# The second layer's query and key pieces as 512-column products, evacuated by halves

## The chip, the cores and the metric

The kernel runs on one core of a Trainium2 chip. The time is the device time of one execution in microseconds, and the reference figure is the median of three runs.

## The reference

Two transformer blocks run one after the other on 256 tokens of width 1024, in fp32. The change is in the second block's attention. Cut to what matters:

```python
def split_heads(h, w_qkv):
    qkv = (h @ w_qkv).reshape(b, s, 3, N_HEADS, HEAD_DIM)   # 16 heads of 64
    ...
def chunk_relpos_attention(h, w_qkv, w_o, rel_bias):        # h = rms_norm(x)
    q, k, v = split_heads(h, w_qkv)
    ...
    sc = einsum('bhqd,bhkd->bhqk', q_blk, k) * scale + bias
    p = softmax(sc)
    outs.append(einsum('bhqk,bhkd->bhqd', p, v))
    return merge_heads(concatenate(outs)) @ w_o
```

`q` and `k` are transposed products of the weights' columns with the normalised input: for 128 columns of `w_qkv` (two heads) a result of 128 rows by 256 tokens.

## The kernel before, in words

Every engine has its own program, written out by hand; nothing reorders it. Semaphores are the only links, and each engine takes its instructions in the written order.

**Weights come in pieces** of 128x2048 numbers, in a ring of three slots. The queue of SP loads piece n into `raw`; ACT copies it into `w_hi`, rounded to the shorter format that the products take (`hi(n)`, L771); DVE subtracts that from `raw` and leaves the rest in `w_lo` (`lo(n)`, L1282). `hi(n)` waits until the product of piece n-3 is done (`piece_used`), the product of piece n waits for `lo(n)`.

**A product is three matmuls**, high weights by high input, high by low, low by high, into the same PSUM region. The input lies transposed in `h_both`: for each of eight blocks k, 256 high columns (`h_hi`) and behind them 256 low ones (`h_lo`).

**The stage of the change** makes eight pieces j = 0 to 7, queries and keys in turn: piece 2i holds the query columns of heads 4i to 4i+3, piece 2i+1 their key columns. A piece has two halves f of 128 columns, that is two pairs of heads p. Before, `stationary_slice` (L1950 to L1952 in the trace, through `product`) puts half f into columns 256f to 256f+255 of one bank, 6 or 7 by the parity of j, with 3 matmuls of 256 columns for each k: 24 for a half. DVE evacuates a whole piece by one multiplication (L1789) with the query scale and `r_row`, the token's normalisation, into `qT2` or `kT2`, and counts `evac_qk2`. PE waits for it two pieces later, when the bank's turn comes again.

**Attention runs between the pieces.** From piece 2 on, PE does after the first half `begin2(j-2)`: the scores of pair p = j-2 (`scores2`, L2655, into banks 2 and 3) and, for every second pair, the products with the values of two pairs (`pv2`, L2682 and L2684); after the second half `end2(j-2)`: the transposes of the probabilities of pair j-3 (`turn2`, L2666). DVE adds the bias and takes the maximum (`bias_max`, L1774, two per pair), later scales the probabilities (`normalise2`, L1721 and L1723). ACT takes the exponentials (`exp2`, L1134, two per pair) and copies the transposed probabilities out of PSUM (`copy_pt`, L1127, two per pair).

**Order of DVE in round j:** `bias_max` of both heads of pair j-2, the evacuation of piece j, `normalise2` of both heads, in rounds 5 and 7 the low part of a finished attention output (`mix_lo`, L1710), then `lo` of piece j+3. **Order of ACT in round j:** both `exp2` of pair j-2, both `copy_pt` of pair j-3, in rounds 5 and 7 `mix_hi` (L807), then `hi` of piece j+3.

**Behind piece 7** PE goes on with `begin2(6)` and `end2(6)`, a first column half of the output projection (`o2_cols`), `scores2(7)`, and then projection, values and transposes in turn.

Of the kernel before, what the change touches and what calls it, by code (L numbers as in the profile page):

```python
# [30 lines left out]
ALU = mybir.AluOpType  # L31
ACT = mybir.ActivationFunctionType
AX = mybir.AxisListType

P = 128
D = 1024
KB = D // P
S = 256
TB = S // P
PIECE = 2048  # L40
RING = 3
# [14 lines left out]
H2, HD2, CHUNK = 16, 64, 64  # L56
# [17 lines left out]
P_QK2 = P_V2 + 4  # L74
# [9 lines left out]
T_AB, T_AMIX, T_FFN0, T_C, T_LAT, T_CMIX, T_FFN1, T_2, T_2MIX, T_GLU = range(10)  # L84
# [51 lines left out]
def build(nc, d, out):  # L136

    ctx = ExitStack()
    with ctx:
# [3 lines left out]
        def sem(name):  # L143
            return ctx.enter_context(nc.semaphore(name))
# [4 lines left out]
        w_hi = sb("w_hi", [P, RING, PIECE], F32R)  # L149
        w_lo = sb("w_lo", [P, RING, PIECE], F32R)  # L150

        x = sb("x", [P, TB, D])
        xn = sb("xn", [P, TB, D])
        h_both = sb("h_both", [P, KB, 2, S], F32R)
        h_hi, h_lo = h_both[:, :, 0, :], h_both[:, :, 1, :]
# [14 lines left out]
        r_row = sb("r_row", [P, S])  # L170
# [105 lines left out]
        qT2 = c2(8, S)  # L276
        kT2 = c2(8, S)
# [4 lines left out]
        def probT_of(h):  # L282
# [17 lines left out]
        piece_used = sem("piece_used")  # L300
# [102 lines left out]
            [sem(f"{n}{i}") for i in range(2)]  # L403
            for n in ("scores", "maxed", "exped", "normed", "pturned", "pcopied", "pv")]
        evac_qk2 = sem("evac_qk2")
        evac_v2 = sem("evac_v2")
        bias_ready = sem("bias_ready")

# [70 lines left out]
        def bank(b, n=1):  # L479
            return psum[:, b:b + n, :].rearrange("p b c -> p (b c)")  # L480
# [785 lines left out]
        def _(dve):  # L1266
# [113 lines left out]
            for q in range(2):  # L1380
                ins = dve.tensor_tensor(gate_groups(q, gw_lo), gate_groups(q, None), gate_groups(q, gw_hi),
                                        ALU.subtract)
# [24 lines left out]
                                          op1=ALU.subtract))  # L1407
# [342 lines left out]
            for tb in range(TB):  # L1750
                rs_wait(f"fin{tb}")
                for half in range(2):
                    cs = slice(half * 512, (half + 1) * 512)
# [25 lines left out]
            def normalise2(h):  # L1779
                normalise(h, 1, psm2, pinv2, [prob2[:, h % 4, 0:P], prob2[:, h % 4, P:3 * P]])  # L1780

            for j in range(8):
                if j >= 2:
                    bias_max(2 * j - 4)
                    bias_max(2 * j - 3)

                dve.wait_ge(piece_used, P_QK2 + j + 1)
                dst = (kT2 if j % 2 else qT2)[:, 2 * (j // 2):2 * (j // 2) + 2, :]
                dve.scalar_tensor_tensor(out=dst, in0=bank(6 + j % 2).rearrange("p (b t) -> p b t", b=2),  # L1789
                                         scalar=1.0 if j % 2 else float(HD2) ** -0.5,  # L1790
                                         in1=r_row[:, :].unsqueeze(1).to_broadcast([P, 2, S]),
                                         op0=ALU.mult, op1=ALU.mult).then_inc(evac_qk2, 1)
                if j >= 2:
                    normalise2(2 * j - 4)
                    normalise2(2 * j - 3)
                if j in (5, 7):
                    mix_lo(T_2MIX, (j - 5) // 2, OUT2[(j - 5) // 2])
                if j < 7:
                    lo(P_QK2 + j + RING)
# [147 lines left out]
        def _(pe):  # L1947
# [68 lines left out]
            def stationary_slice(slot, t, b, i, between=None, first_use=False):  # L2016

                wh = w_hi[:, slot, :].rearrange("p (k c) -> p k c", k=KB)
                wl = w_lo[:, slot, :].rearrange("p (k c) -> p k c", k=KB)
                f = i // 2  # L2020
                for k in range((i % 2) * KB // 2, (i % 2 + 1) * KB // 2):
                    if first_use and f == 0 and k % 2 == 0:
                        h_wait(t, k)
                    ins = product(bank(b)[:, f * S:(f + 1) * S],
                                  (wh[:, k, f * P:(f + 1) * P], wl[:, k, f * P:(f + 1) * P]),
                                  h_block(k), k == 0, k == KB - 1)
                    if i == 3 and k == KB - 1:
                        ins.then_inc(piece_used, 1)
                    if between:
                        between(k)  # L2030

            def stationary(slot, t, b, first_use=False):
                for i in range(4):
                    stationary_slice(slot, t, b, i, first_use=first_use)

            def stationary_both(slot, b, half_done=None):

# [606 lines left out]

            def scores2(p):
                if p % 2 == 0:
                    pe.wait_ge(evac_qk2, p + 2)
                if p == 0:
                    pe.wait_ge(evac_v2, 4)
                else:  # L2650
                    pe.wait_ge(at_max[1], 2 * p)
                for qb, (c0, c1) in enumerate(((0, P), (P, 3 * P))):
                    for g in range(2):
                        rows = slice(HD2 * g, HD2 * (g + 1))
                        ins = pe.matmul(bank(2 + g)[:, c0:c1], qT2[rows, p, qb * P:(qb + 1) * P],  # L2655
                                        kT2[rows, p, 0:c1 - c0], start=True, stop=True)
                        if qb:
                            ins.then_inc(at_s[1], 1)
# [11 lines left out]
            def pv2(p):  # L2670

                if p % 2 == 0:
                    return
                pe.wait_ge(at_ptsb[1], 2 * p + 2)
                if p >= 4:
                    pe.wait_ge(evac_qk2, 7 + (p - 5) // 2)
                for pair in (p - 1, p):
                    c0 = (pair % 2) * S
                    heads = [(h, psum[HD2 * (h % 2):HD2 * (h % 2 + 1), OUT2[p // 2], c0:c0 + S])
                             for h in (2 * pair, 2 * pair + 1)]  # L2680
                    for h, out_h in heads:
                        pe.matmul(out_h, v2[:, 0, h * HD2:(h + 1) * HD2], probT_of(h)[:, 0:S], start=True, stop=False)  # L2682
                    for h, out_h in heads:
                        pe.matmul(out_h[:, P:S], v2[:, 1, h * HD2:(h + 1) * HD2], probT_of(h)[:, S:3 * P],  # L2684
                                  start=False, stop=True).then_inc(at_pv[1], 1)

            def begin2(p):

                if p < H2 // 2:
                    scores2(p)  # L2690
                if p >= 2:
                    pv2(p - 2)

            def end2(p):

                if 1 <= p <= H2 // 2:
                    turn2(p - 1)

            for j in range(8):
                split(P_QK2 + j)  # L2700
                if j >= 2:
                    pe.wait_ge(evac_qk2, j - 1)
                for i in range(4):
                    stationary_slice((P_QK2 + j) % RING, T_2, 6 + j % 2, i)
                    if j >= 2 and i == 1:
                        begin2(j - 2)
                    if j >= 2 and i == 3:
                        end2(j - 2)

            def o2_cols(j, tb, h):  # L2710
                return out_cols(mixed(T_2MIX, j), (P_O2 + j) % RING, tb, h, j == 0, j == 3)
# [153 lines left out]
```

## Time and profile before

| | us |
|---|---|
| median of 3 runs | 876.01 (875.19 to 876.16) |
| span of the profiled execution, first to last instruction | 874.4 |
| PE busy in it | 865.6 (99%) |
| DVE busy | 617.7 (71%) |
| ACT busy | 444.2 (51%) |
| stage of the eight pieces | 594.6 to 652.4 |

For the profiled execution the trace gives the span; the three timed runs lie 0.8 to 1.8 us above it. All times below count from the span's start. The granted TensorE clock is 1.00 in each of the stage's windows. PE is the matmul engine, PEld its weight loads, which lie beside matmuls. A matmul's length in a row holds its way through the array, and the next one starts earlier, so the pace is read from starts. The same is true of DVE and ACT: an operation's row can reach 0.1 us into the next one.

### The profile page before, as it was taken

To read this page: it belongs to the slowest core of one execution; us is meant where nothing else is said; L and a number is where in the kernel's file an instruction comes from. 1 tells how busy PE (TensorE), PEld (TensorE's weight loads), DVE (VectorE), ACT (ScalarE), POOL (GpSimd) and SP (SyncE) were. 2 spreads that over 40 slices of the span, in tenths; PEclk is the share of its full clock that TensorE was granted. 3 is DMA by queue.
4 is the path that set the end of the run, shared out by engine and by line. 5 is a ranking of instruction groups with operands and counts; after the bars stand their busy time and mean duration, and the time that the engine had idled before them with its cause. 6 is when DMAs were issued, how large, how long until landed. Compare 5 with 4: busy or idle time off the path is not lost.

```text
span 874.4 us, 12419 instructions
## 1 busy us (share of the span) xinstructions
PE 865.6 (99%) x4842; PEld 746.7 (85%) x4842; DVE 617.7 (71%) x783; ACT 444.2 (51%) x595; POOL 78.5 (9%) x115
## 2 busy tenths in 40 slices
PE   9999999999999999999999999999999999999997
PEld 8988888888888988778888888879987888888886
DVE  6899877766666678857666666675765876676675
ACT  5697553433333578745333333373555844434432
POOL 3474110000000020011000000020000200000000
PEclk9999999999999999999999999999999999999999
DMA  9665356565555362376655555537443456555541
GB/s 299 221 209 190 109 183 213 169 216 191 188 188 194 119 191 83 106 254 199 210 192 189 191 188 195 189 135 239 145 144 97 134 178 218 193 188 195 192 145 48
DMA packets 98393, 155.86 MB, mean 178 GB/s; under 512 B 4143, under 2 KB 73420, under 8 KB 98348
## 3 DMA queue, kind: packets, MB, share of 16 engines
q1 hardware_dynamic: 95644, 149.37, 51.0%
q0 software_dynamic: 1648, 5.80, 2.1%
q8 instruction: 30, 0.49, 0.2%
q10 hardware_dynamic: 1056, 0.07, 0.1%
q14 instruction: 15, 0.12, 0.0%
HBM read 153.62 MB, written 1.09 MB: 177 GB/s over the span
## 4 chain that ended last, share of the span: by engine, by line
PE 96%; DVE 1%; ACT 1%; DMA 1%; POOL 0%; issue 0%; SPq 0%; DVEq 0%; POOLq 0%; ACTq 0%
PE psum L2043 21%; PE psum L1950 17%; PE psum L1951 17%; PE psum L1952 17%; PE psum L2049 11%; PE psum L2544 1%; PE psum L2575 1%; PE psum L2655 1%; PE psum L1971 1%; PE psum L2221 1%; PE psum L2557 1%; PE psum L2318 1%; PE psum L2009 1%; PE psum L2014 1%; PE psum L2010 1%; PE psum L2666 1%
## 5 line engine op out<-in xcount | busy, mean ns | idle before, releaser
L1282 DVE TENSOR_TENSOR w_lo<-raw,w_hi 128x2048 fp32r<-128x2048 f32 (+3 forms) x116 | 259.6, 2248 | 87.3 <-ACT w_hi L771 44.6
L2043 PE MATMUL psum<-h_both,w_hi 128*128 128x512 f32 x800 | 190.0, 389 | 0.0
L2043 PEld LDWEIGHTS psum<-h_both,w_hi 128*128 128x128 f32 x800 | 149.3, 188 | 30.4
L771 ACT ACTIVATE w_hi<-raw 128x2048 fp32r<-128x2048 f32 (+2 forms) x71 | 129.5, 1836 | 37.7 <-PE psum L1952 31.9
L1950 PE MATMUL psum<-w_hi,g_hi 128*128 128x512 f32 x368 | 144.7, 393 | 0.0
L1951 PE MATMUL psum<-w_lo,g_hi 128*128 128x512 f32 x368 | 143.7, 391 | 0.0
L1952 PE MATMUL psum<-w_hi,g_lo 128*128 128x512 f32 x368 | 143.3, 389 | 0.0
L789 ACT ACTIVATE w_hi<-raw 128x2048 fp32r<-128x2048 f32 x66 | 125.8, 1911 | 23.9 <-PE psum L1952 23.9
L2049 PEld LDWEIGHTS psum<-h_both,w_lo 128*128 128x128 f32 x800 | 102.7, 191 | 4.0
L2049 PE MATMUL psum<-h_both,w_lo 128*128 128x256 f32 x800 | 103.9, 283 | 0.0
L964 ACT ACTIVATE g_hi<-g_mul 128x512 fp32r<-128x512 f32 x32 | 20.2, 633 | 162.7 <-DVE g_mul L1597 162.7
L1950 PE MATMUL psum<-w_hi,h_both 128*128 128x512 f32 (+1 forms) x202 | 82.1, 406 | 0.5 <-DVE w_lo L1282 0.5
L1952 PEld LDWEIGHTS psum<-w_hi,g_lo 128*128 128x128 f32 x368 | 69.1, 188 | 14.8
L1950 PEld LDWEIGHTS psum<-w_hi,g_hi 128*128 128x128 f32 x368 | 69.3, 188 | 13.5 <-issue 0.5
L1951 PEld LDWEIGHTS psum<-w_lo,g_hi 128*128 128x128 f32 x368 | 69.3, 188 | 12.5
L1952 PE MATMUL psum<-w_hi,h_both 128*128 128x512 f32 (+1 forms) x202 | 77.9, 386 | 0.0
L1951 PE MATMUL psum<-w_lo,h_both 128*128 128x512 f32 (+1 forms) x202 | 77.7, 384 | 0.0
L641 POOL TENSOR_SCALAR msq<-ssq 128x1 f32<-128x1 f32 (+1 forms) x22 | 15.5, 706 | 673.5 <-ACT junk L815 654.4
L1593 DVE TENSOR_REDUCE g_act<-psum 128x512 f32<-128x1024 f32 x30 | 36.7, 1223 | 31.7 <-PE psum L2049 31.7
L1297 DVE TENSOR_TENSOR w_lo<-raw,w_hi 128x2048 fp32r<-128x2048 f32 x18 | 40.7, 2289 | 21.7 <-ACT w_hi L789 21.7
L1950 PE MATMUL psum<-h_both,w_hi 128*128 128x256 f32 x176 | 50.7, 288 | 0.0
L1951 PE MATMUL psum<-h_both,w_hi 128*128 128x256 f32 x176 | 49.8, 283 | 0.0
(303 smaller groups left out, 1150.9 us busy)
## 6 DMA issues: line engine op xcount, KB each, us to landing
raw<-in_ffn_w SPq DMA_DIRECT2D x64, 1024.0 KB, 5.4
raw<-in_w_qkv SPq DMA_DIRECT2D x12, 1024.0 KB, 5.2
raw<-in_ab_w_in SPq DMA_DIRECT2D x11, 1024.0 KB, 6.1
raw<-in_w_gate SPq DMA_DIRECT2D x11, 1024.0 KB, 5.4
raw<-in_w_up SPq DMA_DIRECT2D x11, 1024.0 KB, 5.4
raw<-in_w_down SPq DMA_DIRECT2D x11, 1024.0 KB, 5.6
raw<-in_ab_w_out SPq DMA_DIRECT2D x4, 1024.0 KB, 5.0
raw<-in_c_w_out SPq DMA_DIRECT2D x4, 1024.0 KB, 6.4
```

The costliest lines, as they stand in the source:

```text
L641: step(pool.tensor_scalar(msq[:, c0:c0 + n], ssq[:, c0:c0 + n], 1.0 / w, EPS, ALU.mult, ALU.add))
L771: ins = act.activation(dst, src, ACT.Copy)
L789: act.activation(w_hi[:, slot, :], raw[:, slot, :], ACT.Copy).then_inc(hi_ready, 1)
L964: act.activation(g_hi[:, r, :], g_mul[:, r, :], ACT.Copy).then_inc(g_hi_ready, 1)
L1282: ins = dve.tensor_tensor(dst, src, high, ALU.subtract)
L1297: dve.tensor_tensor(w_lo[:, slot, :], raw[:, slot, :], w_hi[:, slot, :], ALU.subtract)\
L1593: ins = dve.tensor_reduce(g_act[:, r, :].rearrange("p (f t) -> p f t", f=2), sums_of(hidden_banks(c)), AX.X, ALU.add)
L1950: pe.matmul(dst, stat[0], mov[0], start=first, stop=False, skip_group_check=shared)
L1951: pe.matmul(dst, stat[0], mov[1], start=False, stop=False, skip_group_check=shared)
L1952: return pe.matmul(dst, stat[1], mov[0], start=False, stop=last, skip_group_check=shared)
L2043: pe.matmul(bank(b + f), wh[:, k, f * P:(f + 1) * P], h_both[:, k, :, :].rearrange("p u s -> p (u s)"), start=k == 0, stop=False, skip_gro ...
L2049: ins = pe.matmul(bank(b + f)[:, 0:S], wl[:, k, f * P:(f + 1) * P], h_hi[:, k, :], start=False, stop=k == KB - 1, skip_group_check=True)
```

## The change

Each half of a piece becomes a product of its own bank: half f always goes to bank 6+f. For each k one matmul of 512 columns takes the high weights with high and low input together (columns 0 to 255 of the bank get high by high, 256 to 511 high by low), and then eight matmuls of 256 columns add the low weights by the high input. The two column halves of the bank are then to be summed. DVE does that for each half apart: a sum over the pair of columns (a reduction out of PSUM, 512 to 256 columns, into the unused first columns of `xn`), and behind it, with a wait for its result, the multiplication into `qT2` or `kT2`. New semaphores are `qk2_half` (first half of a piece made) and `qk2_sum`; `evac_qk2` now counts halves. PE waits before half f of piece j for the evacuation of half f of piece j-1.

```diff
+            def qk2_out(j, f):
+                if f == 0:
+                    dve.wait_ge(qk2_half, j + 1)
+                else:
+                    dve.wait_ge(piece_used, P_QK2 + j + 1)
+                both = xn[:, 0, f * S:(f + 1) * S]
+                dve.tensor_reduce(both, bank(6 + f).rearrange("p (u t) -> p t u", u=2), AX.X, ALU.add).then_inc(qk2_sum, 1)
+                dve.wait_ge(qk2_sum, 2 * j + f + 1)
+                dve.scalar_tensor_tensor(out=(kT2 if j % 2 else qT2)[:, 2 * (j // 2) + f, :], in0=both,
+                                         scalar=1.0 if j % 2 else float(HD2) ** -0.5, in1=r_row[:, :],
+                                         op0=ALU.mult, op1=ALU.mult).then_inc(evac_qk2, 1)
             for j in range(8):
+                qk2_out(j, 0)
                 if j >= 2:
                     bias_max(2 * j - 4)
                     bias_max(2 * j - 3)
-                dve.wait_ge(piece_used, P_QK2 + j + 1)
-                dst = (kT2 if j % 2 else qT2)[:, 2 * (j // 2):2 * (j // 2) + 2, :]
-                dve.scalar_tensor_tensor(out=dst, in0=bank(6 + j % 2).rearrange("p (b t) -> p b t", b=2),
...
+                qk2_out(j, 1)
...
+            def stationary_half(slot, b, f):
...
+                for k in range(KB):
+                    pe.matmul(bank(b), wh[:, k, cs], h_both[:, k, :, :].rearrange("p u s -> p (u s)"),
+                              start=k == 0, stop=False, skip_group_check=True)
+                for k in range(KB):
+                    ins = pe.matmul(bank(b)[:, 0:S], wl[:, k, cs], h_hi[:, k, :],
+                                    start=False, stop=k == KB - 1, skip_group_check=True)
...
                 if p % 2 == 0:
-                    pe.wait_ge(evac_qk2, p + 2)
+                    pe.wait_ge(evac_qk2, 2 * (p + 2))
...
             for j in range(8):
                 split(P_QK2 + j)
-                if j >= 2:
-                    pe.wait_ge(evac_qk2, j - 1)
-                for i in range(4):
-                    stationary_slice((P_QK2 + j) % RING, T_2, 6 + j % 2, i)
-                    if j >= 2 and i == 1:
-                        begin2(j - 2)
-                    if j >= 2 and i == 3:
-                        end2(j - 2)
+                for f in range(2):
+                    if j >= 1:
+                        pe.wait_ge(evac_qk2, 2 * (j - 1) + f + 1)
+                    stationary_half((P_QK2 + j) % RING, 6 + f, f).then_inc(piece_used if f else qk2_half, 1)
+                    if j >= 2:
+                        if f == 0:
+                            begin2(j - 2)
+                        else:
+                            end2(j - 2)
```

On DVE, between round 2 and round 3, the kernel before has this (L1723 ends `normalise2`, L1282 is `lo`, L1774 `bias_max` of one head, which stands twice, L1789 the evacuation):

```order
L1723 TENSOR_SCALAR arena<-arena 128x256
L1282 TENSOR_TENSOR w_lo<-raw,w_hi 128x2048 [waits hi_ready]
L1774 ISA arena<-psum,arena 128x128 [waits exped1,scores1]
L1774 ISA arena 128x1
L1774 ISA arena<-psum,arena 128x256
...
L1789 SCALAR_TENSOR_TENSOR arena<-psum,r_row 128x512 [waits piece_used]
L1721 RECIPROCAL arena<-arena 128x2 [waits exped1]
```

The changed kernel has this there (its lines stand two further down: L1284 is `lo`, L1776 `bias_max`, L1791 the sum of two halves, L1793 the multiplication):

```order
L1725 TENSOR_SCALAR arena<-arena 128x256
L1284 TENSOR_TENSOR w_lo<-raw,w_hi 128x2048 [waits hi_ready]
L1791 TENSOR_REDUCE xn<-psum 128x256 [waits qk2_half]
L1793 SCALAR_TENSOR_TENSOR arena<-xn,r_row 128x256 [waits qk2_sum]
L1776 ISA arena<-psum,arena 128x128 [waits exped1,scores1]
L1776 ISA arena 128x1
L1776 ISA arena<-psum,arena 128x256
...
L1791 TENSOR_REDUCE xn<-psum 128x256 [waits piece_used]
L1793 SCALAR_TENSOR_TENSOR arena<-xn,r_row 128x256 [waits qk2_sum]
L1723 RECIPROCAL arena<-arena 128x2 [waits exped1]
```

Two instructions have come between `lo` and the first `bias_max`, and the evacuation behind `bias_max` has become two.

On PE, in piece 4 of the changed kernel (L2053 is a matmul of 512 columns, L2056 of 256, L2679 the scores):

```order
L2053 MATMUL psum<-h_both,w_hi 128x512 [waits evac_qk2,lo_ready]
L2053 MATMUL psum<-h_both,w_hi 128x512 x7
L2056 MATMUL psum<-h_both,w_lo 128x256 x8
L2679 MATMUL psum<-arena 128x128 [waits maxed1,evac_qk2]
L2679 MATMUL psum<-arena 128x128
L2679 MATMUL psum<-arena 128x256 x2
L2053 MATMUL psum<-h_both,w_hi 128x512 [waits evac_qk2]
```

In the kernel before each half there is 24 rows of L1950, L1951 and L1952 in turn, 256 columns each, and the second half has no wait of its own. The scores stand at the same place in both.

## Rows read from the trace of the kernel before

**Rows 1.** The page, busy time, share and count by engine.
```profile
PE 865.6 (99%) x4842; PEld 746.7 (85%) x4842; DVE 617.7 (71%) x783; ACT 444.2 (51%) x595; POOL 78.5 (9%) x115
```

**Rows 2.** Windows over pieces 4 and 5: length, busy PE, PEld, DVE, ACT, POOL; clock; DMA.
```profile
619.70:627.10 7.40, 7.40 (x64) 6.93 (x64) 5.34 (x16) 4.12 (x11) 0.00 (x0) 1.00 0.39 128
627.10:636.00 8.90, 8.90 (x81) 7.98 (x80) 5.34 (x16) 5.16 (x15) 0.00 (x0) 1.00 0.51 177
```

**Rows 3.** Timeline of PE, end of piece 4: start, length, engine, line, operation.
```profile
627.08 0.28 PE L1952 MATMUL psum<-h_both,w_lo 128*128 128x256 f32 x1
627.20 0.82 PE L2666 MATMUL psum<-ident,arena 128*128 128x128 f32 x6
```

**Rows 4.** Timeline of DVE, rounds 2, 5 and 6: start, length, operation, idle before.
```profile
608.37 2.29 DVE L1282 TENSOR_TENSOR w_lo<-raw,w_hi 128x2048 fp32r<-128x2048 f32 x1 [1.32 <-ACT w_hi L771]
...
639.82 2.29 DVE L1282 TENSOR_TENSOR w_lo<-raw,w_hi 128x2048 fp32r<-128x2048 f32 x1 [0.91 <-ACT w_hi L771]
642.03 0.28 DVE L1774 CUSTOM_DVE_ANT_0 arena<-psum,arena 128x128 f32<-128x128 f32 x1
...
642.58 0.28 DVE L1774 CUSTOM_DVE_ANT_0 arena<-psum,arena 128x128 f32<-128x128 f32 x1
...
643.75 0.69 DVE L1789 SCALAR_TENSOR_TENSOR arena<-psum,r_row 128x512 f32<-128x512 f32 x1 [0.53 <-PE psum L1952]
644.36 0.16 DVE L1721 RECIPROCAL arena<-arena 128x2 f32<-128x2 f32 x1
...
647.14 2.29 DVE L1282 TENSOR_TENSOR w_lo<-raw,w_hi 128x2048 fp32r<-128x2048 f32 x1 [1.38 <-ACT w_hi L771]
```

**Rows 5.** Timeline of ACT in pieces 5 and 6, columns alike.
```profile
637.38 0.61 ACT L807 ACTIVATE g_hi<-psum 128x512 fp32r<-128x512 f32 x1
637.86 1.93 ACT L771 ACTIVATE w_hi<-raw 128x2048 fp32r<-128x2048 f32 x1
642.70 0.40 ACT L1134 ACTIVATE arena<-arena 128x128 f32<-128x128 f32 x1 [2.91 <-DVE arena L1774]
...
644.47 0.84 ACT L1127 ACTIVATE g_act<-psum 128x384 f32<-128x384 f32 x2
645.21 1.90 ACT L771 ACTIVATE w_hi<-raw 128x2048 fp32r<-128x2048 f32 x1
```

**Rows 6.** Timeline of DVE at the program's end, same operations on halves.
```profile
856.29 0.68 DVE L1874 TENSOR_REDUCE g_mul<-psum 128x256 f32<-128x512 f32 x1
857.01 0.42 DVE L1878 TENSOR_TENSOR g_mul<-g_act,g_mul 128x256 f32<-128x256 f32 x1
857.92 0.42 DVE L1884 TENSOR_TENSOR g_lo<-g_mul,g_hi 128x256 fp32r<-128x256 f32 x1 [0.48 <-ACT g_hi L1245]
858.26 0.68 DVE L1874 TENSOR_REDUCE g_mul<-psum 128x256 f32<-128x512 f32 x1
```

**Rows 7.** Timeline of PE at the program's end, the gated block's last up piece.
```profile
851.87 2.00 PE L2043 MATMUL psum<-h_both,w_hi 128*128 128x512 f32 x8
853.71 1.11 PE L2049 MATMUL psum<-h_both,w_lo 128*128 128x256 f32 x8
854.66 2.00 PE L2043 MATMUL psum<-h_both,w_hi 128*128 128x512 f32 x8
```

**Rows 8.** Waits of the whole stage, 590 to 690 us: who waited, total, times, longest.
```profile
PEld psum L2655 <- DVE arena L1789: 0.4, 1, 0.4
```

**Rows 9.** Timeline of DVE and PE behind piece 7, columns alike.
```profile
652.65 0.69 DVE L1789 SCALAR_TENSOR_TENSOR arena<-psum,r_row 128x512 f32<-128x512 f32 x1 [2.10 <-PE psum L1952]
...
654.57 0.68 DVE L1710 TENSOR_TENSOR g_lo<-psum,g_hi 128x512 fp32r<-128x512 f32 x1
655.17 0.28 DVE L1774 CUSTOM_DVE_ANT_0 arena<-psum,arena 128x128 f32<-128x128 f32 x1
...
653.39 0.93 PE L2655 MATMUL psum<-arena 64*128 64x128 f32 x8
...
656.58 0.93 PE L2655 MATMUL psum<-arena 64*128 64x128 f32 x8
```

More of the change, by code:

```diff
@@ L405, in build @@
         evac_qk2 = sem("evac_qk2")
+        qk2_half = sem("qk2_half")
+        qk2_sum = sem("qk2_sum")
         evac_v2 = sem("evac_v2")
@@ L1785, in _ @@
                     bias_max(2 * j - 3)
-                dve.wait_ge(piece_used, P_QK2 + j + 1)
-                dst = (kT2 if j % 2 else qT2)[:, 2 * (j // 2):2 * (j // 2) + 2, :]
-                dve.scalar_tensor_tensor(out=dst, in0=bank(6 + j % 2).rearrange("p (b t) -> p b t", b=2),
-                                         scalar=1.0 if j % 2 else float(HD2) ** -0.5,
-                                         in1=r_row[:, :].unsqueeze(1).to_broadcast([P, 2, S]),
-                                         op0=ALU.mult, op1=ALU.mult).then_inc(evac_qk2, 1)
+                qk2_out(j, 1)
                 if j >= 2:
@@ L2034, in stationary @@
                     stationary_slice(slot, t, b, i, first_use=first_use)
+            def stationary_half(slot, b, f):
+                wh = w_hi[:, slot, :].rearrange("p (k c) -> p k c", k=KB)
+                wl = w_lo[:, slot, :].rearrange("p (k c) -> p k c", k=KB)
+                cs = slice(f * P, (f + 1) * P)
+                for k in range(KB):
[4 more added lines that the diff above has]
+                                    start=False, stop=k == KB - 1, skip_group_check=True)
+                return ins
             def stationary_both(slot, b, half_done=None):
@@ L2675, in pv2 @@
                 if p >= 4:
-                    pe.wait_ge(evac_qk2, 7 + (p - 5) // 2)
+                    pe.wait_ge(evac_qk2, 15 + (p - 5) // 2)
                 for pair in (p - 1, p):
```

## The prediction

> **What bounds the kernel now.** I read the page first, then windows over the stage's pieces, then the waits, then the timelines of PE, DVE and ACT beside each other. The page has PE busy for 865.6 of 874.4 us, 99% [rows 1], so at first sight only less PE work helps and only a new PE wait hurts. In the stage of the change PE has no gap: pieces 4 and 5 last 7.40 and 8.90 us, each wholly busy on PE, with DVE at 5.34 us in both and ACT at 4.12 and 5.16 [rows 2]. DVE with 60 to 70% looks free. It is not, for what it does is a ring with ACT, and the timelines show how long one turn is.
>
> A turn can be read in round 6, where neither waits for PE. DVE starts `lo` at 639.82 and gets to `bias_max` at 642.03, that is 2.21 us [rows 4]. ACT starts its exponentials at 642.70, 0.67 us later, having idled 2.91 for them; two exponentials take 1.77 (to 644.47), two copies 0.74 (to 645.21) [rows 5]. Then comes `hi`, and `lo` of the next round starts at 647.14, 1.93 us behind it [rows 4]. The sum is 2.21 + 0.67 + 1.77 + 0.74 + 1.93 = 7.32 us. In round 5 `mix_hi` stands in the ring too, 0.48 us (637.38 to 637.86) [rows 5], which makes 7.80. PE takes 7.40 or 8.90 a piece in turn, mean 8.15 [rows 2]. So the ring keeps up with PE with 0.3 to 0.8 us a piece to spare. That is the number on which the change is decided.
>
> **PE: what the change gives.** Before, a half is 24 matmuls of 256 columns at a pace of 0.12 us [rows 3], 2.88 us. After, it is eight of 512 and eight of 256. The kernel already has just that sequence at its end: the eight wide ones start at 851.87, the narrow ones at 853.71, the next half at 854.66 [rows 7], 2.79 us. So 0.09 us a half, and for 16 halves 1.44 us. Nothing else leaves PE; 128 weight loads go, which lie beside matmuls.
>
> In the Trainium skill, "TensorE: Matmul & The Clock Gate", section "Wait — 56ns, not 53.3ns?", a warm matmul costs its columns at 2.4 GHz plus about 2.5 ns. By that rule 128 matmuls fewer would give an estimated 0.3 us instead of 1.44. The rows disagree with it here (two narrow ones take 0.24 us, a wide one 0.23), and I go by the rows.
>
> **DVE: what it costs.** The evacuation of a piece was one multiplication, 0.69 us long, with the next operation 0.61 us behind its start (643.75 to 644.36) [rows 4]. Now it is, twice, a sum over 512 PSUM columns and a multiplication of 256. The end of the kernel has this pair as well: the sum starts at 856.29 and lasts 0.68, the dependent operation starts at 857.01, so 0.72 behind the sum's start, and lasts 0.42; an operation of that size lets the next one start after 0.34 (857.92 to 858.26) [rows 6]. One pair is therefore 0.72 + 0.34 = 1.06 us of DVE, and its result is there after 0.72 + 0.42 = 1.14. Mine is a multiplication with a scalar factor, where that one is plain, so the bounds: 0.94, if the sum lets its successor in 0.08 early like the old evacuation and the wait is free; 1.20, if the successor waits for the end of the 0.42 and as much again as the 0.04 of the first gap is lost. I take 1.06, the row of the same shapes.
>
> On that wait the Trainium skill, "VectorE: DVE Perf Modes", section "The DRAIN you can't avoid", says that a semaphore between chained Vector operations costs nothing extra. By it the pair would be near the lower bound, and the sum below 1.2 instead of 2.0. The rows show a successor 0.08 early without a wait and 0.04 late with one, so I keep 1.06.
>
> The place matters more than the amount. The pair of the second half stands where DVE waits for ACT's exponentials anyway, so rounds 2 to 6 hide it. The pair of the first half stands between `lo` and the first `bias_max`, and ACT idles for `bias_max` [rows 5]: it is in the ring, whole. A turn becomes 7.32 + 1.06 = 8.38, with `mix_hi` 8.86. PE wants a piece every 8.15 - 0.18 = 7.97 us. The ring now falls behind by 0.4 to 0.9 us a piece.
>
> **The sum, as a schedule.** Pieces 0 and 1 have no attention and end 4 x 0.09 = 0.36 earlier, and `lo` of round 1, which waits for `hi` and that for piece 1, moves from 608.37 to 608.01 [rows 4]. Round 2 has no copies yet: the next `lo` follows after 2.21 + 1.06 + 0.67 + 1.77 + 1.93 = 7.64, at 615.65. Then 8.38: 624.03. 8.38: 632.41. 8.86: 641.27 (before 639.82). 8.38: 649.65 (before 647.14). That `lo` ends at 651.86. Then come the first pair (652.92), both `bias_max` at 0.55 (642.03 to 642.58 [rows 4], to 654.02) and the second pair, with its result at 655.16. Before, the last evacuation was done at 652.65 + 0.69 = 653.34, and PE stood waiting for it, 0.4 us [rows 8], starting its scores at 653.39 [rows 9]. So the scores of pair 6 start 1.82 us later.
>
> What PE has behind them moves along, with one small addition. ACT's exponentials of round 7 start at 652.92 + 0.67 = 653.59 and end at 655.36, copies to 656.10, `mix_hi` 0.61 to 656.71. DVE is through the second pair and the scaling at 655.08 + 1.31 (evacuation to `mix_lo`, 652.65 to 654.57, less the 0.61) = 656.39, and so waits 0.36 for it; `mix_lo` takes 0.60 (654.57 to 655.17), and the scores of pair 7 can start after 0.55 + 0.67 more, at 658.57. PE would want them at 656.58 + 1.82 = 658.40 [rows 9]. That adds 0.17: 1.99, about **2.0 us**. Behind that PE is fed as before, and over the whole run it is idle for 1% only [rows 1], so nothing is given back.
>
> Seen from PE this is mainly three waits. The first halves of pieces 5 and 7 wait for the first half before them to be evacuated, which is done at 624.03 + 2.21 + 1.14 = 627.38 and at 641.27 + 3.35 = 644.62. PE comes to piece 5 at 627.20 - 0.90 (ten halves) + 0.6 for the transposes [rows 3] = 626.9 and waits 0.5; two pieces of 8.90 + 7.40 - 0.36 later it comes to piece 7 at 643.3 and waits 1.3; after 8.72 more it comes to the scores of pair 6 at 653.3 and waits 1.8, where it waited 0.4. With the 0.17, less the old 0.4 and PE's 1.44, that is 1.9, the same within 0.1.
>
> The differences are taken within the profiled execution (span 874.4 us); the median of the runs, 876.01, lies 1.6 above, which I leave unchanged: 876.0 + 2.0 = 878.0. With the pair at 0.94, seven of them in the chain (first pairs of rounds 2 to 7, and the last second pair) take off 0.84: +1.2, 877.2. At 1.20 they add 1.0: +3.0, 879.0.
>
> **The rivals.**
> *PE stays the bound.* Were the ring to hide the first pair, all of 1.44 us would be saved: 874.6. For it speaks PE's 99% and that DVE is idle for more than 2 us of each round [rows 2]. Against it: the 0.3 to 0.8 us to spare are less than 1.06, and each link of the ring is a written order. By the fixed cost per matmul that the Trainium skill states ("TensorE: Matmul & The Clock Gate", the section above) this rival would give only an estimated 875.7.
> *Half hidden.* The ring falls behind later or less, with the pair at its lower bound (1.2 us) and each of five turns shorter by a further 0.1 to 0.2 us where links overlap: 0.2 to 0.7, with the forecast's low end about 0 to 1.7 us, middle 876.9. It needs a turn of 8.1 us or less. For it speaks that rows of neighbours overlap by 0.1 us throughout; against it that the 7.32 is taken from starts, so the overlap is in it already.
> *The ring and PE in one chain.* If PE's new waits move the transposes behind ACT's exponentials, the copies wait too, and each of four turns from round 4 gets some 0.5 us (six transposes last until 0.82 us behind their start [rows 3]): +4.0, 880.0. Against it: piece 5 starts at 627.4 and ends on PE at 627.4 + 8.72 - 0.6 = 635.5, its transposes at 636.3, and ACT's exponentials of that round end at 632.41 + 2.21 + 1.06 + 0.67 + 1.77 = 638.1, so there are 1.8 us to spare.
>
> **How the numbers follow.** The forecast gets 0.66, PE as the bound 0.07, half hidden 0.20, one chain 0.07. A change of 0.2% is 1.75 us, about what can be told from none. Faster by more would need more than the 1.44 that PE has to give: 0.04, for what I may have misread there. Within 0.2% are the rest of that rival, half hidden, and the part of the forecast's own range (877.2 to 879.0) below 877.76: 0.33. Slower: 0.63. The range of 8 in 10 takes in the own range and reaches into half hidden below and towards one chain above: 876.3 to 879.6.
>
> **What would show it.** In the changed profile PE waits for the multiplication L1793 before the first halves of pieces 5 and 7 and before the scores of pair 6; `lo` starts follow each other at 8.4 and 8.9 us from round 2 on; a half on PE lasts 2.79; a sum 0.68 with its multiplication 0.72 behind. The forecast is wrong if `lo` keeps PE's pace (then a link of the ring was idle after all), if PE does not wait in piece 7, or if time is given back behind 658 us.

## The result and the profile after

The changed kernel takes 878.82 us and the kernel before, on the same chip, 876.12 us (medians of six executions each). One execution of each was disturbed; without it the changed kernel lies between 878.31 and 879.41 us, the kernel before between 875.19 and 876.20, and the ratio is 1.0035, with a 95% interval of 1.0024 to 1.0045. That is slower by about 3.1 us (2.1 to 3.9). The two medians differ by 2.7 us, which the interval takes in. The forecast was 878.0. The profiled executions differ by 2.2 us in span, 876.6 against 874.4; why that is less than 3.1 is told at the end of this section.

In the code after the change a few lines have moved: on DVE, L1284 is `lo`, L1791 the sum, L1793 the multiplication behind it, L1776 `bias_max`; on ACT, L773 is `hi` and L1136 the exponential; on PE, L2053 and L2056 are the wide and the narrow matmuls of a half, L2679 the scores and L2690 the transposes.

The page's first line, busy time, share and count by engine, answers to [rows 1]:

```profile
PE 863.9 (99%) x4714; PEld 738.3 (84%) x4714; DVE 629.2 (72%) x807; ACT 443.8 (51%) x595; POOL 79.0 (9%) x115
```

128 matmuls are gone and PE is busy 1.7 us less, yet the span has grown; DVE has 11.5 us more. The page still says 99% for PE and does not tell where the time went. The stage does. The next two fences are windows from the stage's first matmul to the scores of pair 6, and from the scores of pair 7 to the end (length, then busy time of PE, PEld, DVE, ACT, POOL; clock; DMA), first before, then after:

```profile
594.64:653.39 58.75, 58.62 (x495) 54.67 (x493) 37.40 (x96) 31.47 (x69) 0.00 (x0) 1.00 0.51 166
656.58:874.40 217.82, 211.94 (x1151) 181.65 (x1150) 147.60 (x146) 98.66 (x119) 7.83 (x14) 0.99 0.48 159
```

```profile
593.54:655.52 61.98, 58.08 (x367) 48.07 (x365) 48.63 (x120) 30.40 (x66) 0.00 (x0) 1.00 0.47 153
658.86:876.60 217.74, 211.90 (x1150) 181.67 (x1150) 147.66 (x146) 98.87 (x119) 7.87 (x14) 0.99 0.48 159
```

The stretch to the scores of pair 6 is 3.23 us longer. PE's busy time in it falls by 0.54 and its idle time rises from 0.13 to 3.90. Behind the scores of pair 7 both kernels need the same to the end, 217.82 and 217.74, so nothing is given back.

The waits that make up the 3.90 stand in PE's timeline of the changed kernel (start, length, engine, line, operation, and in brackets the idle time before it and who ended it):

```profile
593.54 1.98 PE L2053 MATMUL psum<-h_both,w_hi 128*128 128x512 f32 x8
...
596.30 2.00 PE L2053 MATMUL psum<-h_both,w_hi 128*128 128x512 f32 x8
...
600.34 2.08 PE L2053 MATMUL psum<-h_both,w_hi 128*128 128x512 f32 x8 [1.08 <-DVE arena L1793]
...
603.21 2.00 PE L2053 MATMUL psum<-h_both,w_hi 128*128 128x512 f32 x8
...
606.00 2.00 PE L2053 MATMUL psum<-h_both,w_hi 128*128 128x512 f32 x8
...
626.59 0.82 PE L2690 MATMUL psum<-ident,arena 128*128 128x128 f32 x6
627.77 2.08 PE L2053 MATMUL psum<-h_both,w_hi 128*128 128x512 f32 x8 [0.36 <-DVE arena L1793]
...
643.25 0.82 PE L2690 MATMUL psum<-ident,arena 128*128 128x128 f32 x6
645.04 2.09 PE L2053 MATMUL psum<-h_both,w_hi 128*128 128x512 f32 x8 [0.98 <-DVE arena L1793]
...
653.23 0.82 PE L2690 MATMUL psum<-ident,arena 128*128 128x128 f32 x6
655.52 0.93 PE L2679 MATMUL psum<-arena 64*128 64x128 f32 x8 [1.48 <-DVE arena L1793]
...
658.86 0.93 PE L2679 MATMUL psum<-arena 64*128 64x128 f32 x8
```

There are four: 1.08 + 0.36 + 0.98 + 1.48 = 3.90. Three are the ones foretold, before pieces 5 and 7 and before the scores of pair 6. The first, 1.08 before piece 1, is the second longest and is not in the forecast. The brackets count from the end of the row before. Read from starts, the waits are a little longer, about 1.25, 0.60, 1.21 and 1.71: a half takes 2.79 us where nothing waits (603.21 to 606.00), and behind the start of six transposes the next matmul starts after 0.58 (619.28 to 619.86).

DVE's timeline shows why, columns alike. First the kernel before, at the stage's entrance:

```profile
597.95 2.29 DVE L1282 TENSOR_TENSOR w_lo<-raw,w_hi 128x2048 fp32r<-128x2048 f32 x1 [4.42 <-ACT w_hi L771]
600.71 0.69 DVE L1789 SCALAR_TENSOR_TENSOR arena<-psum,r_row 128x512 f32<-128x512 f32 x1 [0.47 <-PE psum L1952]
```

Then the changed kernel, from its entrance through one turn of the ring and on to the last:

```profile
596.84 2.29 DVE L1284 TENSOR_TENSOR w_lo<-raw,w_hi 128x2048 fp32r<-128x2048 f32 x1 [4.42 <-ACT w_hi L773]
599.05 0.68 DVE L1791 TENSOR_REDUCE xn<-psum 128x256 f32<-128x512 f32 x1
599.77 0.42 DVE L1793 SCALAR_TENSOR_TENSOR arena<-xn,r_row 128x256 f32<-128x256 f32 x1
...
608.22 2.29 DVE L1284 TENSOR_TENSOR w_lo<-raw,w_hi 128x2048 fp32r<-128x2048 f32 x1 [0.86 <-ACT w_hi L773]
...
615.88 2.29 DVE L1284 TENSOR_TENSOR w_lo<-raw,w_hi 128x2048 fp32r<-128x2048 f32 x1 [0.55 <-ACT w_hi L773]
...
624.27 2.29 DVE L1284 TENSOR_TENSOR w_lo<-raw,w_hi 128x2048 fp32r<-128x2048 f32 x1 [1.55 <-ACT w_hi L773]
626.48 0.68 DVE L1791 TENSOR_REDUCE xn<-psum 128x256 f32<-128x512 f32 x1
627.20 0.42 DVE L1793 SCALAR_TENSOR_TENSOR arena<-xn,r_row 128x256 f32<-128x256 f32 x1
627.54 0.28 DVE L1776 CUSTOM_DVE_ANT_0 arena<-psum,arena 128x128 f32<-128x128 f32 x1
...
632.66 2.29 DVE L1284 TENSOR_TENSOR w_lo<-raw,w_hi 128x2048 fp32r<-128x2048 f32 x1 [1.54 <-ACT w_hi L773]
...
641.54 2.29 DVE L1284 TENSOR_TENSOR w_lo<-raw,w_hi 128x2048 fp32r<-128x2048 f32 x1 [1.11 <-ACT w_hi L773]
...
649.94 2.29 DVE L1284 TENSOR_TENSOR w_lo<-raw,w_hi 128x2048 fp32r<-128x2048 f32 x1 [1.55 <-ACT w_hi L773]
```

At the entrance, DVE's queue holds `lo` of piece 2 in front of the first evacuation. Before, that cost nothing: DVE was done with `lo` and idled 0.47 us until the evacuation of the whole piece could begin. Now a first evacuation can begin after half of piece 0, at about 596.5, and stands behind the same `lo` until 599.05; it is done at 600.19, and PE, which has finished piece 0 at 599.26, goes on at 600.34. Further on is the ring. The starts of `lo` follow each other after 7.66, 8.39, 8.39, 8.88 and 8.40 us. Each turn has the pair of the first half in it (626.48 to 627.54, 1.06 us), and ACT waits for it, longer than the 2.91 of [rows 5]:

```profile
628.21 0.40 ACT L1136 ACTIVATE arena<-arena 128x128 f32<-128x128 f32 x1 [3.97 <-DVE arena L1776]
```

The plainest view of the change is the chain of waits, cut to this stretch, with each line's share of it. Before:

```profile
by line: PE psum L1950 27.2%; PE psum L1952 25.7%; PE psum L1951 25.7%; PE psum L2655 10.1%; PE psum L2666 5.6%; PE psum L2682 3.2%; PE psum L2684 1.4%; DVE arena L1789 1.1%; issue 0.1%
```

After (the view cuts the line off):

```profile
by line: DVE w_lo L1284 20.6%; ACT w_hi L773 19.1%; ACT arena L1136 13.2%; issue 11.5%; DVE arena L1776 7.4%; DVE xn L1791 6.5%; PE psum L2053 5.9%; PE psum L2056 2.9%; ACT g_act L1129 2.8%; ACT g_mul L1129 2.8%; DVE arena L1793 1.5%; ACT g
```

Before, 98.9% of the chain is PE. After, the two lines of PE among those shown have 8.8% and the chain goes round between DVE and ACT, while the page gives PE 99% both times.

One caution on times. The stage starts at 594.64 before and at 593.54 after, 1.1 us earlier, though nothing ahead of it was changed. The difference is there from the start of the program (an early copy on ACT starts at 23.60 before and at 22.50 after), and over the nine profiles of this study the stage starts anywhere from 593.54 to 594.75. So the stage is measured from its own start: to the scores of pair 7 it takes 61.94 us before (594.64 to 656.58) and 65.32 after (593.54 to 658.86), **+3.38**. The 1.1 us at the start hide a part of that in the two spans. The timed runs have starts of their own, which are not on record one by one; 3.38 lies inside the interval of their ratio.

### The profile page after: what moved, and what is told of

Same layout as the page of the kernel before. It is cut to its first block, busy times and chain, and to the rows that moved or that the text cites. A ratio compares the mean times of both kernels' runs of the same rounds, so it can differ in the third digit from the quotient of the medians.

```text
span 876.6 us, 12188 instructions
## 1 busy us (share of the span) xinstructions
PE 863.9 (99%) x4714; PEld 738.3 (84%) x4714; DVE 629.2 (72%) x807; ACT 443.8 (51%) x595; POOL 79.0 (9%) x115
## 3 DMA queue, kind: packets, MB, share of 16 engines
HBM read 153.62 MB, written 1.09 MB: 176 GB/s over the span
## 4 chain that ended last, share of the span: by engine, by line
PE 88%; DVE 4%; ACT 4%; SPq 1%; issue 1%; DMA 1%; POOL 0%; DVEq 0%; POOLq 0%; ACTq 0%
PE psum L2067 21%; PE psum L1961 15%; PE psum L1962 15%; PE psum L1963 15%; PE psum L2073 11%; DVE w_lo L1284 2%; ACT w_hi L773 2%; PE psum L2568 1%; ACT arena L1136 1%; PE psum L2599 1%; PE psum L1982 1%; PE psum L2581 1%; DMA g_act<-in_ab_ws 1%; SPq L528 1%; PE psum L2342 1%
## 5 line engine op out<-in xcount | busy, mean ns | idle before, releaser
L1284 DVE TENSOR_TENSOR w_lo<-raw,w_hi 128x2048 fp32r<-128x2048 f32 (+3 forms) x116 | 259.7, 2248 | 89.1 <-ACT w_hi L773 46.4
L773 ACT ACTIVATE w_hi<-raw 128x2048 fp32r<-128x2048 f32 (+2 forms) x71 | 129.4, 1837 | 36.9 <-PE psum L1963 22.8
L1961 PEld LDWEIGHTS psum<-w_hi,h_both 128*128 128x128 f32 x202 | 38.0, 188 | 8.7 <-DVE w_lo L1284 1.4
L1963 PEld LDWEIGHTS psum<-w_hi,h_both 128*128 128x128 f32 x202 | 37.9, 188 | 7.6
```

What stands on the lines that cost most here:

```text
L773: ins = act.activation(dst, src, ACT.Copy)
L1284: ins = dve.tensor_tensor(dst, src, high, ALU.subtract)
L1961: pe.matmul(dst, stat[0], mov[0], start=first, stop=False, skip_group_check=shared)
L1963: return pe.matmul(dst, stat[1], mov[0], start=False, stop=last, skip_group_check=shared)
```

## The experiments

The theory had by then two parts: the ring with the first pair in it (2.0 us, as forecast), and the entrance, where `lo` of piece 2 blocks the first evacuation (about 1.3 us). Rival A: DVE simply has more to do, wherever it stands. Rival B: PE's new form and its closer waits cost the time. The kernels e1 to e4 ran on one chip with the kernel before at 875.62 us, and e5 to e7 on one with 875.63.

**e1: the entrance alone.** `lo` of piece 2 goes behind the first half's evacuation of piece 0.

```diff
-            for j in range(4):
+            for j in range(3):
...
                 qk2_out(j, 0)
+                if j == 0:
+                    lo(P_QK2 + 2)
```

Expected: 

> The changed kernel with one edit: the low part of piece 2 (the DVE operation that stood in front of the first evacuation) is made after the evacuation of piece 0's first half. Theory (the ring of DVE and ACT costs 2.0 us net, and a wait of PE at the entrance, in piece 1's first half, another 1.2): the wait of 1.1 us before piece 1 goes, the turns stay at 8.4 us, time +2.0 us over the kernel before (ratio 1.0023). Rival A (DVE's total work is what counts, not its place): no change against the changed kernel, about +3.1 us (1.0035). Rival B (the new form of the matmuls and their extra waits on PE is what costs): no change either, +3.1 us.

Measured: 877.81 us, ratio 1.0024 [1.0015, 1.0033]. PE's timeline:

```profile
644.46 2.08 PE L2055 MATMUL psum<-h_both,w_hi 128*128 128x512 f32 x8 [0.98 <-DVE arena L1793]
...
654.93 0.93 PE L2681 MATMUL psum<-arena 64*128 64x128 f32 x8 [1.49 <-DVE arena L1793]
```

The wait before piece 1 is gone, and the one before piece 5 falls from 0.36 to 0.13 (PE idles 2.60 us in all to the scores of pair 6, of which the two waits shown are 2.47). The stage takes 63.98 us (594.29 to 658.27), 1.34 less than the changed kernel and 2.04 more than before. `lo` of round 1 starts 13.36 us behind the stage's start (607.65), where it was 14.68 in the changed kernel and the forecast had 13.37. The turns stay at 8.40. So with the entrance mended the kernel does what was forecast for it.

**e2: the ring alone.** Both `bias_max` go in front of the first pair, so that the exponentials no longer wait for it.

```diff
             for j in range(8):
-                qk2_out(j, 0)
                 if j >= 2:
                     bias_max(2 * j - 4)
                     bias_max(2 * j - 3)
+                qk2_out(j, 0)
                 qk2_out(j, 1)
```

Expected: 

> The changed kernel with one edit: in each round DVE takes both bias and maximum operations before the evacuation of the first half, so that the first pair is out of the ring; the same instructions otherwise. Theory: turns from low part to low part 7.3 to 7.5 us as before the change, PE's waits in pieces 5 and 7 go or fall to 0.3, the entrance wait of 1.1 us stays; time about +0.7 us over the kernel before (1.0008). Rival A (DVE's total work): unchanged, +3.1 us. Rival B (PE): unchanged, +3.1 us.

Measured: 876.79 us, ratio 1.0012 [1.0003, 1.0021]. A turn of DVE:

```profile
623.27 2.29 DVE L1284 TENSOR_TENSOR w_lo<-raw,w_hi 128x2048 fp32r<-128x2048 f32 x1 [0.56 <-ACT w_hi L773]
625.49 0.28 DVE L1776 CUSTOM_DVE_ANT_0 arena<-psum,arena 128x128 f32<-128x128 f32 x1
...
626.59 0.68 DVE L1791 TENSOR_REDUCE xn<-psum 128x256 f32<-128x512 f32 x1
627.31 0.42 DVE L1793 SCALAR_TENSOR_TENSOR arena<-xn,r_row 128x256 f32<-128x256 f32 x1
...
630.61 2.29 DVE L1284 TENSOR_TENSOR w_lo<-raw,w_hi 128x2048 fp32r<-128x2048 f32 x1 [0.49 <-ACT w_hi L773]
```

The turn is 7.34 us instead of 8.39. The same operations stand in it as often; only their order differs. The wait of 1.08 before piece 1 is still there, and the stage is 63.12 us (594.07 to 657.19), 1.18 over before. The time is 1.1 us over the kernel before, where 0.7 was expected. That this rest is the entrance is shown by the next kernel, which differs from this one in the entrance alone and lies 1.30 lower.

**e3: both.** The edits of e1 and e2 together.

Expected: 

> Both edits of the two kernels before this one together: low part of piece 2 after the first evacuation, bias and maximum ahead of the first half's evacuation. Theory: the two costs are apart and add, so no entrance wait and turns as before; PE keeps most of its 1.44 us, less 0.4 at the scores of pair 6 (a pair takes 1.14 us to its result, the old evacuation 0.69) and some 0.3 in waits: -0.5 us (0.9994). Rival A and rival B: +3.1 us.

Measured: 875.38 us, ratio 0.9996 [0.9987, 1.0005]; the stage takes 61.82 us (594.49 to 656.31), 0.12 under before. What PE still waits for:

```profile
643.57 2.06 PE L2055 MATMUL psum<-h_both,w_hi 128*128 128x512 f32 x8 [0.21 <-DVE arena L1793]
...
653.12 0.93 PE L2681 MATMUL psum<-arena 64*128 64x128 f32 x8 [0.59 <-DVE arena L1793]
```

All of the loss is gone with two moves in DVE's order, although every sum and every multiplication is still there. This refutes rival A. Of the gain that PE has to give little is left: 0.12 in the stage, where 0.5 was expected, and in the runs a difference that cannot be told from none. To the scores of pair 6, PE's busy time is 57.84 of 58.63 us, where it was 58.62 of 58.75: 0.78 less work, but 0.79 of waiting, the two waits shown, where it was 0.13.

**e4: no sum.** The multiplication reads the first 256 columns of PSUM and the sum is left out. This kernel leaves the products of the high weights with the low input out of q and k; PE still makes them.

```diff
-                both = xn[:, 0, f * S:(f + 1) * S]
-                dve.tensor_reduce(both, bank(6 + f).rearrange("p (u t) -> p t u", u=2), AX.X, ALU.add).then_inc(qk2_sum, 1)
-                dve.wait_ge(qk2_sum, 2 * j + f + 1)
+                both = bank(6 + f)[:, 0:S]
```

Expected: 

> The changed kernel without the sum of the two column halves: each half is evacuated by one multiplication of 256 columns straight out of PSUM. It leaves out the term of high weights by low input in queries and keys. Theory: 0.34 us instead of 1.06 in a turn, so turns of 7.7 us, which is under PE's 7.97: PE is the bound and gets its 1.44 us, less 0.3 to 0.5 at the entrance: -1.1 us (0.9987). Rival A (DVE's total work, which is now the old one within 0.1 us a piece): -1.4 us. Rival B (PE's new form costs): as slow as the changed kernel, +3 us.

Measured: 874.72 us, ratio 0.9988 [0.9979, 0.9997]; stage 61.00 us (594.75 to 655.75), 0.94 under before. PE's matmuls, banks and semaphore waits are those of the changed kernel, only the evacuations that it waits for are shorter, and it is no slower than before but faster by 0.1%: rival B falls. The turn is 7.66 (615.61 to 623.27). The entrance still shows, smaller, for now only two short multiplications stand behind `lo`: PE idles 0.35 us before piece 1:

```profile
597.52 2.00 PE L2051 MATMUL psum<-h_both,w_hi 128*128 128x512 f32 x8
...
600.82 2.08 PE L2051 MATMUL psum<-h_both,w_hi 128*128 128x512 f32 x8 [0.35 <-DVE arena L1791]
```

This is also the kernel that tells what PE's new form is worth, since behind the entrance the ring makes PE wait no more. Two of its scores:

```profile
616.01 0.93 PE L2677 MATMUL psum<-arena 64*128 64x128 f32 x8
...
623.31 0.93 PE L2677 MATMUL psum<-arena 64*128 64x128 f32 x8
```

With the next two, at 630.62 and 639.37, that makes pieces of 7.30, 7.31 and 8.75 us, where they took 7.44, 7.45 and 8.90 before (scores at 615.93, 623.37, 630.82 and 639.72): 0.14 to 0.15 a piece and not 0.18. To the scores of pair 6 the stage takes 57.88, of which 0.35 is idle, against 58.75 with 0.13, so PE's busy time fell by 1.09 us. Busy time still holds a part of the wait at the entrance, for by starts that is 0.51 (597.52 to 600.82 is 3.30, not 2.79). Added up by starts, with that wait and the slower half behind it taken off, the gain is about 1.27: 0.46 up to the scores of pair 0, 0.74 from there to those of pair 5, 0.07 for the last half. Either way it is less than 1.44.

**e5 and e6: the pair alone, in two places.** To the kernel before, with its old matmuls, a spare pair is added: a sum of 512 columns to 256, and a multiplication that waits for it. In e5 it stands before `bias_max` in rounds 2 to 7, in e6 behind the evacuation, before the normalising, in rounds 2 to 6. The two edits stand in one listing here, told apart by the remarks.

```diff
+            def spare_pair():
+                step(dve.tensor_reduce(xn[:, 1, 0:S], xn[:, 0, 0:2 * S].rearrange("p (u t) -> p t u", u=2), AX.X, ALU.add))
+                dve.scalar_tensor_tensor(out=xn[:, 1, S:2 * S], in0=xn[:, 1, 0:S], scalar=1.0, in1=r_row[:, :],
+                                         op0=ALU.mult, op1=ALU.mult)
...
                 if j >= 2:
+                    spare_pair()                     # e5: here
                     bias_max(2 * j - 4)
...
+                if 2 <= j < 7:
+                    spare_pair()                     # e6: here instead
                 if j >= 2:
                     normalise2(2 * j - 4)
```

Expected of e5: 

> The kernel before the change, with one addition: in rounds 2 to 7 DVE makes a spare pair of the same two operations (a sum of 512 into 256 columns and a dependent multiplication of 256, on data that nobody reads) between the low part and the first bias and maximum. PE, its banks and waits are as before. Theory (the ring): turns of 8.4 us, the last evacuation and with it the scores of pair 6 later, +2.4 us (1.0027), though PE has neither the new matmuls nor the new waits. Rival A (DVE's total work): some cost, but the same as with the pair in the other place (next kernel). Rival B (PE's new form): no change.

Expected of e6: 

> The kernel before the change, with the same spare pair in rounds 2 to 6, but behind the evacuation, ahead of the scaling of the probabilities, where DVE would wait for the exponentials or the next high part. Theory: the pair is hidden, turns of 7.3 to 7.5 us, 0.0 us, at most +0.3 (1.0000 to 1.0003). Rival A (DVE's total work): as the kernel with the pair in the other place, so about +2. Rival B: no change.

Measured: e5 878.23 us, ratio 1.0029 [1.0018, 1.0040]; e6 875.57 us, ratio 1.0001 [0.9992, 1.0010]. The stage takes 64.41 us in e5 (594.36 to 658.77), +2.47, and 61.93 in e6 (593.93 to 655.86), the same as before. One turn of DVE in e5:

```profile
624.15 2.29 DVE L1282 TENSOR_TENSOR w_lo<-raw,w_hi 128x2048 fp32r<-128x2048 f32 x1 [1.79 <-ACT w_hi L771]
626.36 0.70 DVE L1783 TENSOR_REDUCE xn<-xn 128x256 f32<-128x512 f32 x1
627.09 0.43 DVE L1785 SCALAR_TENSOR_TENSOR xn<-xn,r_row 128x256 f32<-128x256 f32 x1
627.43 0.28 DVE L1774 CUSTOM_DVE_ANT_0 arena<-psum,arena 128x128 f32<-128x128 f32 x1
...
632.55 2.29 DVE L1282 TENSOR_TENSOR w_lo<-raw,w_hi 128x2048 fp32r<-128x2048 f32 x1 [1.80 <-ACT w_hi L771]
```

and in e6:

```profile
622.77 2.29 DVE L1282 TENSOR_TENSOR w_lo<-raw,w_hi 128x2048 fp32r<-128x2048 f32 x1 [0.43 <-ACT w_hi L771]
624.98 0.28 DVE L1774 CUSTOM_DVE_ANT_0 arena<-psum,arena 128x128 f32<-128x128 f32 x1
...
627.29 0.70 DVE L1783 TENSOR_REDUCE xn<-xn 128x256 f32<-128x512 f32 x1
628.03 0.42 DVE L1785 SCALAR_TENSOR_TENSOR xn<-xn,r_row 128x256 f32<-128x256 f32 x1
...
630.10 2.29 DVE L1282 TENSOR_TENSOR w_lo<-raw,w_hi 128x2048 fp32r<-128x2048 f32 x1 [0.33 <-ACT w_hi L771]
```

Pairs behind the evacuation cost nothing, pairs in front of `bias_max` 2.5 us, with turns of 8.40 against 7.33. The comparison is not quite of like with like, for e5 has six pairs and e6 five. The sixth stands in round 7, in front of the evacuation for which PE waits at the scores of pair 6:

```profile
654.97 0.93 PE L2662 MATMUL psum<-arena 64*128 64x128 f32 x8 [1.68 <-DVE arena L1796]
```

Without it that evacuation would come 1.08 us earlier (the pair takes DVE from 652.04 to 653.12), and as PE idles 1.68 there, the scores too. By this estimate, from e5's own rows, the other five pairs cost some 1.4 us in the ring, against nothing in e6. The ring is real in the kernel before, too, and 7.3 us a turn lie hidden behind a PE that shows next to no gap. Rival A falls a second time.

**e7: the last piece in its old form.** e3, with piece 7 as before the change (24 matmuls of 256 columns, one evacuation), to take the last pair off the way to the scores of pair 6.

```diff
+                if j == 7:
+                    dve.wait_ge(piece_used, P_QK2 + j + 1)
+                    dve.scalar_tensor_tensor(out=kT2[:, 6:8, :], in0=bank(6).rearrange("p (b t) -> p b t", b=2), ...)
+                else:
                     qk2_out(j, 0)
...
+                if j == 7:
+                    pe.wait_ge(evac_qk2, 13)
+                    for i in range(4):
+                        stationary_slice((P_QK2 + j) % RING, T_2, 6, i)
```

Expected: 

> The changed kernel with both edits of e3_both, and the last piece made and evacuated as before the change (24 narrow matmuls a half, one multiplication of 0.69 us). Theory: PE loses 0.18 us on the two narrow halves, and the scores of pair 6 no longer wait for a second pair (0.8 us of wait become 0.4), so 0.2 to 0.3 us better than e3_both: -0.5 us against the kernel before (0.9994). Rival A: as e3_both or 0.1 better. Rival B (PE's form): also better, by as much as one piece of eight.

Measured: 875.28 us, ratio 0.9996 [0.9987, 1.0005]; stage 61.60 us (593.92 to 655.52). PE's wait before the scores of pair 6 falls to 0.20:

```profile
652.33 0.93 PE L2686 MATMUL psum<-arena 64*128 64x128 f32 x8 [0.20 <-DVE arena L1803]
```

The wait did what was expected, but the time cannot be told from e3's (0.1 us less) nor from the kernel before. Of the kernels that compute everything none is measurably faster than the kernel before. By their ratios to that kernel, e3 and e7 are some 3.5 us faster than the changed one (3.5 and 3.7 in the stage).

The stage, to the scores of pair 7, and the runs, side by side (us against the kernel before; times are the ratio's excess over 1 times the before of that chip, and the 95% intervals reach 0.8 to 1.0 us either way):

| kernel | stage | runs |
|---|---|---|
| changed | +3.38 | +3.1 |
| e1, entrance mended | +2.04 | +2.1 |
| e2, ring mended | +1.18 | +1.1 |
| e3, both | -0.12 | -0.4 |
| e4, no sum | -0.94 | -1.1 |
| e5, spare pair in the ring | +2.47 | +2.5 |
| e6, spare pair hidden | -0.01 | +0.1 |
| e7, both, last piece old | -0.34 | -0.4 |

## Why the prediction was right, and where it fell short

The direction and the mechanism of the ring were right, the size was short: 2.0 us forecast, 3.1 measured by the ratio of the runs (2.7 by their medians) and 3.38 in the stage. That 878.82 still lies in the forecast's own range, 877.2 to 879.0, is luck: that range was made for the length of the pair, and the pair came out at the 1.06 of the middle; what was missing was another cost, at the entrance.

*The ring* held. The forecast had turns of 7.64, 8.38, 8.38, 8.86 and 8.38, and the profile has 7.66, 8.39, 8.39, 8.88 and 8.40. From `lo` of round 1 to the scores of pair 6 it gives 47.20 us (608.01 to 655.21), and the profile 47.30. e5 shows that the pair alone does this in the kernel before, e2 and e6 that another place undoes it.

*The pair* held. The sum takes 0.68, the multiplication starts 0.72 behind it, and the next operation 0.34 behind that: 1.06, from the same shapes elsewhere in the program [rows 6]. A multiplication with a scalar factor is no dearer than the plain one.

On that wait, the Trainium skill, "VectorE: DVE Perf Modes", section "The DRAIN you can't avoid", reports a chain of copies that took as long with a semaphore after each as with one at the end. The changed kernel points the other way for the pair: the multiplication, which waits for the sum, starts 0.04 us behind the sum's end in each of the rows above, while `bias_max`, which does not wait for the multiplication, starts 0.08 before that one's end (627.20 + 0.42 against 627.54). The same pair without the wait was not run. The lower bound of 0.94, where the multiplication would start early, did not come.

*The step that failed* is this sentence of the sum: "Pieces 0 and 1 have no attention and end 4 x 0.09 = 0.36 earlier, and `lo` of round 1, which waits for `hi` and that for piece 1, moves from 608.37 to 608.01". Measured from the stage's start, that `lo` was to begin after 13.37 us, where it had been 13.73; it begins after 14.68. That is 1.31 us, and all that follows inherits them: PE starts piece 1 about 1.25 late, and the half behind the wait takes 2.87 (600.34 to 603.21) instead of 2.79. The forecast looked for what the pair holds up in a turn of the ring and not for what holds up the pair before the ring begins. Before, the bank of piece 0 was wanted again at piece 2, 11.5 us behind the stage's start; now that of its first half is wanted at piece 1, after 5.7 (599.26). In front of its evacuation DVE still had a `lo`, and the idle time of only 0.47 us between that `lo` and the old evacuation could have told that an earlier one would stand behind it. e1 takes that `lo` away from there and has the forecast's 13.36.

With it the sum closes: 1.82 forecast for the scores of pair 6, + 1.31 + 0.10 = 3.23, and from there to the scores of pair 7 the profile adds 0.15 (3.34 against 3.19), where 0.17 was forecast: 3.38. (The terms that the forecast gives for this last step add up to 0.13, as 656.71 less 656.39 is 0.32 and not 0.36; the 2.0 stays.)

*PE's gain* was sized too high: 1.44 forecast, 1.09 as busy time and about 1.27 by starts in e4. The 0.09 us a half is right where halves follow each other (603.21 to 606.00 is 2.79), but a piece between scores and transposes gives 0.14 to 0.15 instead of 0.18. In the changed kernel it counts for little, as the ring sets the time. It is a part of what e3's stage lacks against its expectation; the waits of 0.21 and 0.59 are another.

*The three waits* held. The forecast counted PE by starts and had 0.5, 1.3 and 1.8; by starts they are 0.60, 1.21 and 1.71 (the 0.36, 0.98 and 1.48 in brackets count from the end of the transposes' row). Measured from the stage's start, the evacuations that end them came 1.3 to 1.4 us later than forecast and PE 1.4 to 1.6, so the cost at the entrance moved both.

*The rivals.* "PE stays the bound" would have been 1.4 us under the kernel before, and e4, where the ring makes PE wait no more, is 1.1 under; with the sum in its place it did not come. "Half hidden" needed turns of 8.1 us or less, and the four turns with copies in them take 8.39 to 8.88. "The ring and PE in one chain" needed turns 0.5 longer, and there are none; its 880.0 lies 1.2 above the measured time, the forecast 0.8 below, but what was missing had another cause.

## What to carry to other kernels

An engine that is 99% busy can hide a ring between two others that is only a little shorter than its own pace; before adding work to either, add up one turn of the ring from starts in the timeline, and put the work where the ring waits anyway: six spare pairs cost 2.5 us in one place (five of them some 1.4, by the estimate above), and five cost nothing in another. When an evacuation is split, its first part is wanted earlier, so look at what stands in front of it in its engine's queue, at the entrance of the loop as well as in a middle turn. When two profiles are compared, measure a stage from its own start: here the starts alone differed by up to 1.2 us.

## What was not expected of the hardware

What a change of shape costs on PE. Eight matmuls of 512 columns take 1.84 us when a half follows a half (603.21 to 605.05), and 1.95 behind eight scores (609.74 to 611.69 in the changed kernel). The old form lost as much there: its first matmul behind the scores took 0.23 us to the next one's start and not 0.12 (609.98 to 610.21 in the kernel before). Over a piece with scores and transposes the new form loses some 0.03 us more than the old, for the gain is 0.14 to 0.15 and not 0.18. That is found by subtraction; no single row shows where it goes, and why was not tried.

A sum whose operands lie in SBUF is no quicker than one that reads PSUM: 0.70 us in e5 and e6, 0.68 in the changed kernel.
